# Expert weights of a 32-expert layer: the last two of six pieces issued on ScalarE's DMA queue

## The chip, the cores and the metric

The kernel runs on one core of a Trainium2 chip. The metric is the device time of one execution in microseconds. Before the change it is 1278.56 us, the median of three runs (1277.44 to 1279.23).

## The reference

The reference is one decoder block on 256 tokens of width 1024, in float32: two attention mixers, a mixture of experts, and a gated embedding at the end. Only the mixture of experts matters here. Each token picks 4 of 32 experts, and every expert has its own weights:

```python
gu = xe @ w1[e] + b1[e]                     # w1[e]: 1024 x 2048
gate = jnp.minimum(gu[:, :D_FF], SWIGLU_LIMIT)
lin = jnp.clip(gu[:, D_FF:], -SWIGLU_LIMIT, SWIGLU_LIMIT)
act = (lin + 1) * gate * jax.nn.sigmoid(SWIGLU_ALPHA * gate)
return act @ w2[e] + b2[e]                  # w2[e]: 1024 x 1024
```

The rows are then weighted and summed per token. w1 and w2 of one expert are 8 MB and 4 MB, so 32 experts are 384 MB that have to come from HBM once.

## The kernel before

The two mixers, the router and their loads take about the first 300 us. Then the kernel visits the experts in order, one visit per expert, with up to 64 tokens each (a second pass, `rest`, exists for experts with more than 64 tokens and does not run on these inputs).

**The ring.** The weights of an expert come in six pieces of 2 MB, each one DMA into its own sixth of the SBUF tensor `ring`: pieces 0 to 3 are w_e1 (`UP = 4`), pieces 4 and 5 are w_e2. Each is 128 partitions of 16 KB. There is one copy of the ring, so piece i of expert e+1 can be loaded only when TensorE has used piece i of expert e. `load(eng, e, i, signal)` issues one (line 298 for w_e1, line 300 for w_e2) and its landing is counted in `piece[i]`.

**TensorE** (`expert_pe`) does per visit: four bias matmuls (L335), 16 matmuls for each of pieces 0 to 3 (L341), `scatter` of the expert before (8 matmuls, L326, which need `out_ready`), two transposes (L349), `gather` of the next expert's tokens (48 small matmuls, L317), four transposes of the activation (L356), and 16 matmuls for each of pieces 4 and 5 (L365). After each piece it adds one to `pieces_used`.

**ScalarE** (`expert_act`) does four small operations per visit: a sigmoid (L378), two copies of transposes (L380, L382), and, when `pieces_used` says that piece 5 is used, the copy of the output to `oe` (L384), which signals `out_ready`. **VectorE** (`expert_dve`) does the clamps and products.

**SyncE** (SP) issues every load. Its program is in order: expert 0's six pieces are issued before the router is done; then, for experts 1 to 31 and pieces 0 to 5, it waits until `pieces_used` has reached the piece in that slot and issues the next one. After that it issues the five stores of the output.

Engines wait for each other only through these semaphores; nothing else orders the loads but the in-order program of SP and the one DMA queue that it fills.

Of the kernel before, what the change touches and what calls it, by code (L numbers as in the profile page):

```python
# [33 lines left out]
NE, TOPK, DFF = 32, 4, 1024  # L34
# [7 lines left out]
PIECES = 6  # L42
UP = 4
# [51 lines left out]
def block_kernel(nc, io, out):  # L95
    ctx = ExitStack()
    with ctx:
# [3 lines left out]
        def sem(name):  # L101
            return ctx.enter_context(nc.semaphore(name))
# [146 lines left out]
        piece = [sem(f"piece{i}") for i in range(PIECES)]  # L249
# [33 lines left out]
        def expert_sems(tag):  # L283
            names = ("pieces_used", "s_ready", "sel_ready", "xe_ps", "xe_ready", "gc_ready", "lin_ready", "glu_ready", "sig_ready",
                     "act_ready", "at_ps", "at_ready", "wst_ps", "ws_ready", "wst_ready", "out_ready")
            return {n: sem(f"{n}_{tag}") for n in names}
# [5 lines left out]
        first = dict(s=expert_sems("a"), piece=piece, col=0, visits=NE)  # L292
        rest = dict(s=expert_sems("b"), piece=[sem(f"piece_b{i}") for i in range(PIECES)], col=NE, visits=(ROUNDS - 1) * NE)

        def load(eng, e, i, signal):

            if i < UP:
                eng.dma_start(ring3[:, i, :].rearrange("p (r n) -> p r n", r=RUN), w1[e, i]).then_inc(signal[i], 16)
            else:
                eng.dma_start(ring3[:, i, :].rearrange("p (r n) -> p r n", r=RUN2), w2[e, i - UP]).then_inc(signal[i], 16)  # L300
# [72 lines left out]

        def expert_act(sc, a):
            s = a["s"]
            with sc.Fori(0, a["visits"]) as it:
                sc.wait_ge(s["gc_ready"], it + 1)
                nc.scalar.activation(sg, gc, ACT.Sigmoid, scale=ALPHA).then_inc(s["sig_ready"], 1)  # L378
                sc.wait_ge(s["wst_ps"], it + 1)
                nc.scalar.copy(wST, ps[3][:, 0:TT * P]).then_inc(s["wst_ready"], 1)  # L380
                sc.wait_ge(s["at_ps"], it + 1)
                nc.scalar.copy(actT.rearrange("p j t -> p (j t)"), ps[3][:, :]).then_inc(s["at_ready"], 1)  # L382
                sc.wait_ge(s["pieces_used"], it * PIECES + PIECES)
                nc.scalar.copy(oe, ps[2][:, :]).then_inc(s["out_ready"], 1)  # L384

        def expert_dve(ve, a):
            s, col, d = a["s"], a["col"], nc.vector
# [47 lines left out]
        with nc.Block() as block:  # L435
            @block.sync
            def _(sp):
# [49 lines left out]
                sp.wait_ge(hp_ready, 2)  # L487
                sp.dma_start(wple_g[:, 0:2], w_gate[:, 0:2]).then_inc(ld_ple_gate, 16)
                with sp.Fori(1, NE) as e:
                    for i in range(PIECES):  # L490
                        sp.wait_ge(first["s"]["pieces_used"], e * PIECES - PIECES + (i + 1))
                        load(sp, e, i, piece)
                n_max = largest(sp)
# [14 lines left out]
            def _(pool):  # L508
# [50 lines left out]
                for u in range(8):  # L559
                    _, t, j = UNITS[u]  # L560
                    n = P * (t + 1)
                    o = P * (1 - t)
                    if u >= 2:
                        pool.wait_ge(s_log, u - 1)
                    g.tensor_tensor(Bd[u % 2][:, :, 0:n], bias[:, 8 + 2 * j:10 + 2 * j, o:o + n], bm(selm[:, t, 0:n], 2),
                                    ALU.add).then_inc(bd_ready, 1)
                    if u == 7:
                        pool.wait_ge(n_var, 6)
                        rsqrt(ckr[0:NCMP, 0:2], ckr[0:NCMP, 2:4], 1.0 / DH, n_rs)
# [9 lines left out]
            def _(sc):  # L579
# [189 lines left out]
                a.copy(WT, ps[4 + k % 2][0:NE, 0:SEQ]).then_inc(t_ev, 1)  # L769
                n_max = largest(sc)  # L770
                expert_act(sc, first)
                with sc.If(n_max > SLOTS):
                    expert_act(sc, rest)
# [13 lines left out]
            def _(ve):  # L787
# [8 lines left out]
                def norm_sq(n):  # L796
                    _, o, h, _, _ = NORMS[n]
                    ve.wait_ge(z_ev, 2 * (NORM_CHUNK[n] + 1))
                    src = z[:, :, o:o + h * DH]
                    ch(d.tensor_tensor(sq[:, :, 0:h * DH], src, src, ALU.mult))  # L800
                    d.tensor_reduce(r16[:, :, 0:h], sq[:, :, 0:h * DH].rearrange("p t (h e) -> p t h e", h=h), AX.X, ALU.add).then_inc(n_var, 1)
# [648 lines left out]
```

## Time and profile before

| what | value |
|---|---|
| median of three runs | 1278.56 us |
| the profiled execution | 1279.72 us |
| its span | 1277.8 us |
| TensorE busy | 1162.4 us (91%) |
| VectorE busy | 282.9 us (22%) |
| ScalarE busy | 211.2 us (17%) |
| moved by DMA | 448.08 MB, mean 351 GB/s |
| loads of the ring | 192 of 2048 KB |

The span is the time from the first to the last instruction; the profiled execution's own time is 1.9 us longer. All durations in the rows come from this one execution. Engines in the rows: PE is TensorE, PEld its weight loads, DVE VectorE, ACT ScalarE, POOL GpSimd, SPq the DMA-issuing instructions of SyncE. Times in the rows are microseconds from the start of the span unless marked otherwise.

### The profile page before, as it was taken

The page shows a single profiled execution, that of the slowest core. Times are in us where ns is not written, and L with a number is a line of the kernel's source. Part 1 is how long each engine was busy: PE and PEld are TensorE (multiplying, and loading weights), DVE is VectorE, ACT ScalarE, POOL GpSimd, SP SyncE. Part 2 cuts the span into 40 slices and gives each one's busy share as a digit, 9 for nine tenths or more (in the row PEclk, how much of TensorE's full clock was granted, in tenths as well). Part 3 has the DMA queues.
Part 4 walks back from the last instruction along what each step waited for, and adds up shares of the span by engine and source line. Part 5 has one row for each costly group of instructions (what it writes and reads, how often), then busy time and mean ns, then how long its engine had stood idle before and what let it go on. Part 6 is the DMA issues. An engine that isn't in the chain of part 4 may idle for free.

```text
span 1277.8 us, 15921 instructions
## 1 busy us (share of the span) xinstructions
PE 1162.4 (91%) x6386; PEld 481.4 (38%) x6386; DVE 282.9 (22%) x791; ACT 211.2 (17%) x431; POOL 34.1 (3%) x49
## 2 busy tenths in 40 slices
PE   7999999998999999888899899999898998999988
PEld 4455544444334333333333333333333333333334
DVE  1473534273112111111111111111111121111112
ACT  2223434112111111111111111111111111111111
POOL 2121100000000000000000000000000000000000
PEclk9999999996999999999999999999999999999999
DMA  9835040980999999999999999999999999999950
GB/s 292 297 132 184 14 132 4 395 311 18 404 429 428 428 429 429 428 428 429 429 429 428 428 429 429 428 428 428 430 429 428 428 429 429 429 428 428 430 238 33
DMA packets 51149, 448.08 MB, mean 351 GB/s; under 512 B 9250, under 2 KB 11911, under 8 KB 26455
## 3 DMA queue, kind: packets, MB, share of 16 engines
q1 hardware_dynamic: 49678, 442.24, 83.2%
q0 software_dynamic: 1264, 5.27, 1.2%
q10 hardware_dynamic: 184, 0.29, 0.1%
q8 instruction: 13, 0.21, 0.1%
q14 instruction: 10, 0.07, 0.0%
HBM read 446.71 MB, written 4.22 MB: 353 GB/s over the span
## 4 chain that ended last, share of the span: by engine, by line
DMA 57%; PE 39%; DVE 2%; ACT 1%; issue 1%; SPq 0%; ACTq 0%; POOL 0%; DVEq 0%
DMA ring<-in_w_e 56%; PE ps L341 12%; PE ps L1173 7%; PE ps L1255 5%; PE ps L365 2%; PE ps L1396 2%; PE ps L1286 2%; PE ps L1219 2%; PE ps L1246 1%; PE ps L1343 1%; PE ps L326 1%; PE ps L1227 1%; PE ps L317 1%; DVE oT L1006 1%; DMA oT<-in_b_e 0%
## 5 line engine op out<-in xcount | busy, mean ns | idle before, releaser
L341 PE MATMUL ps<-ring,wbuf 128*64 128x512 f32 x2048 | 464.4, 598 | 67.5 <-DMA ring<-in_w_e 67.0
L341 PEld LDWEIGHTS ps<-ring,wbuf 128*64 128x64 f32 x2048 | 139.9, 137 | 374.2 <-issue 229.1
L365 PE MATMUL ps<-ring,wbuf 128*64 128x512 f32 x1024 | 226.8, 595 | 21.6 <-ACT wbuf L382 21.6
L416 DVE TENSOR_SCALAR wbuf<-ps 128x512 f32<-128x512 f32 x32 | 22.1, 692 | 748.4 <-PE ps L341 748.4
L365 PEld LDWEIGHTS ps<-ring,wbuf 128*64 128x64 f32 x1024 | 70.7, 137 | 155.6 <-issue 127.9
L378 ACT ACTIVATE wbuf<-wbuf 128x512 f32<-128x512 f32 x32 | 20.2, 630 | 511.3 <-DVE wbuf L416 511.3
L1173 PE MATMUL ps<-wbuf,hT 128*128 128x512 f32 (+2 forms) x224 | 87.2, 549 | 1.0 <-ACT hT L599 1.0
L326 PE MATMUL ps<-wbuf 64*128 64x512 f32 x264 | 65.6, 615 | 0.7 <-ACT wbuf L384 0.7
L1255 PE MATMUL ps<-wbuf,hT 128*128 128x512 f32 x128 | 62.2, 615 | 0.0
L1173 PEld LDWEIGHTS ps<-wbuf,hT 128*128 128x128 f32 x224 | 43.3, 195 | 41.8 <-issue 39.0
L384 ACT COPY wbuf<-ps 128x512 f32<-128x512 f32 x32 | 18.8, 586 | 230.0 <-PE ps L365 230.0
L317 PE MATMUL ps<-misc,gat 128*128 128x64 bf16 x1584 | 53.4, 193 | 0.0
L317 PEld LDWEIGHTS ps<-misc,gat 128*128 128x128 bf16 x1584 | 52.4, 98 | 1.1 <-issue 0.8
L378 ACT ACT_TABLE_LOAD x32 | 41.1, 1283 | 0.8 <-issue 0.3
L326 PEld LDWEIGHTS ps<-wbuf 64*128 64x128 f32 x264 | 22.7, 186 | 43.1 <-issue 41.5
L396 DVE TENSOR_TENSOR wbuf<-ps,misc 128x512 f32<-128x512 f32 x33 | 22.8, 692 | 36.2 <-PE ps L317 36.2
L1255 PEld LDWEIGHTS ps<-wbuf,hT 128*128 128x128 f32 x128 | 23.5, 200 | 19.2 <-issue 18.9
L1286 PE MATMUL ps<-wbuf,oT 128*128 128x512 f32 x64 | 27.9, 593 | 1.0 <-ACT gat L700 1.0
L1396 PE MATMUL ps<-wbuf,ring 128*128 128x512 f32 (+1 forms) x80 | 27.9, 508 | 0.5 <-ACT ring L777 0.5
L674 ACT ACTIVATE ring<-ring 128x128 f32<-128x128 f32 (+1 forms) x48 | 21.5, 448 | 39.8 <-DVE ring L959 39.8
L1306 PE MATMUL ps<-wbuf,hT 128*128 128x512 f32 x64 | 28.0, 592 | 0.0
L948 DVE CUSTOM_DVE_ANT_0 ring<-ps,ring 128x128 f32<-128x128 f32 (+1 forms) x48 | 16.6, 349 | 48.5 <-PE ps L1219 48.4
(234 smaller groups left out, 702.7 us busy)
## 6 DMA issues: line engine op xcount, KB each, us to landing
ring<-in_w_e SPq DMA_DIRECT2D x192, 2048.0 KB, 24.3
wbuf<-in_w_in SPq DMA_DIRECT2D x9, 2048.0 KB, 9.0
wbuf<-in_w_out SPq DMA_DIRECT2D x1, 4096.0 KB, 14.1
rel_rows_repeated<-rel_rows POOLq DMA_DIRECT2D x1, 3072.0 KB, 18.8
wbuf<-in_w_ple_gate SPq DMA_DIRECT2D x1, 3072.0 KB, 17.2
ring<-rel_rows_repeated POOLq DMA_DIRECT2D x1, 2048.0 KB, 10.7
wbuf<-in_w_branch_a SPq DMA_DIRECT2D x2, 1024.0 KB, 9.7
wbuf<-in_w_branch_b SPq DMA_DIRECT2D x1, 2048.0 KB, 17.4
```

The costliest lines, as they stand in the source:

```text
L317: l = mm(O[:, k * SLOTS:(k + 1) * SLOTS], hp[:, q, t, rows_of(k)], S[:, t, :], start=t == 0 and q == 0, stop=t == TT - 1 and q == 2)
L326: l = mm(ps[4 + 2 * t + n][:, :], wST[h, t * P:(t + 1) * P], oe[h, :], start=False, stop=False, skip_group_check=True)
L341: l = mm((G, Lb)[n // 2][(n % 2) * SLOTS:(n % 2 + 1) * SLOTS, :], xeT[:, k, :], ring3[:, i, r * 2 * DFF + n * 512:r * 2 * DFF + (n + 1) * ...
L365: l = mm(O[n * SLOTS:(n + 1) * SLOTS, :], actT[:, r, h * SLOTS:(h + 1) * SLOTS], ring3[:, i, r * DM + n * 512:r * DM + (n + 1) * 512], sta ...
L378: nc.scalar.activation(sg, gc, ACT.Sigmoid, scale=ALPHA).then_inc(s["sig_ready"], 1)
L396: d.tensor_tensor(xeT, ps[2][:, :].rearrange("p (k c) -> p k c", k=KT), bc(gT[:, 16:24], SLOTS), ALU.mult).then_inc(s["xe_ready"], 1)
L1173: l = mm(ps[2 * (c % 2) + t][:, 0:n], hTv[:, k, t * P:(t + 1) * P], wv[:, k, :], start=k == 0, stop=k == KT - 1)
L1219: mm(ps[2 + u % 2][:, 0:2 * n], q[:, j, t * P:(t + 1) * P], k[:, :, 0:n], start=True, stop=True).then_inc(s_ps, 1)
L1255: l = mm(ps[t][:, :], hTv[:, k, t * P:(t + 1) * P], wbuf[:, WBUF[c] * 4096 + k * 512:WBUF[c] * 4096 + (k + 1) * 512], start=k == 0, stop=k ...
L1286: l = mm(ps[2 * (i % 2) + m_][:, :], oTv[:, m_, j, t * P:(t + 1) * P], (wa, wb)[m_][:, j, n:n + 512], start=j == 0, stop=j == 3)
L1306: l = mm(ps[i][:, :], hTv[:, k, t * P:(t + 1) * P], wo[:, k, n:n + 512], start=k == 0, stop=k == KT - 1)
L1396: l = mm(ps[4 + i % 4][:, 0:w_], x3T[:, k, t * P:(t + 1) * P], wple_g[:, k, n:n + w_], start=k == 0, stop=k == KT - 1)
```

## The change

SP's loop over experts 1 to 31 issues pieces 0 to 3 only. Pieces 4 and 5 of expert it+1 are issued by ScalarE in visit `it`, after its wait for the use of piece 5 and ahead of the copy to `oe`. So that the last visit issues nothing, ScalarE's loop runs 31 times and the 32nd visit is written out behind it. The loads of expert 0, and the second pass, stay as they were.

```diff
         def expert_act(sc, a):
             s = a["s"]
-            with sc.Fori(0, a["visits"]) as it:
+
+            def visit(it):
                 sc.wait_ge(s["gc_ready"], it + 1)
...
                 sc.wait_ge(s["pieces_used"], it * PIECES + PIECES)
+
+            def down(it):
                 nc.scalar.copy(oe, ps[2][:, :]).then_inc(s["out_ready"], 1)
 
+            if a is first:
+                with sc.Fori(0, NE - 1) as it:
+                    visit(it)
+                    for i in range(UP, PIECES):
+                        load(sc, it + 1, i, piece)
+                    down(it)
+                visit(NE - 1)
+                down(NE - 1)
+            else:
+                with sc.Fori(0, a["visits"]) as it:
+                    visit(it)
+                    down(it)
...
                 with sp.Fori(1, NE) as e:
-                    for i in range(PIECES):
+                    for i in range(UP):
                         sp.wait_ge(first["s"]["pieces_used"], e * PIECES - PIECES + (i + 1))
                         load(sp, e, i, piece)
```

## Rows read from the trace of the kernel before

**Rows 1.** The span in 40 equal slices: granted TensorE clock, busy share of DMA.

```profile
PEclk9999999996999999999999999999999999999999
DMA  9835040980999999999999999999999999999950
```

**Rows 2.** Page: DMA queue; chain of waits by line; issues of the ring.

```profile
q1 hardware_dynamic: 49678, 442.24, 83.2%
...
DMA ring<-in_w_e 56%; PE ps L341 12%; PE ps L1173 7%; PE ps L1255 5%; PE ps L365 2%; PE ps L1396 2%; PE ps L1286 2%; PE ps L1219 2%; PE ps L1246 1%; PE ps L1343 1%; PE ps L326 1%; PE ps L1227 1%; PE ps L317 1%; DVE oT L1006 1%; DMA oT<-in_b_e 0%
...
ring<-in_w_e SPq DMA_DIRECT2D x192, 2048.0 KB, 24.3
```

**Rows 3.** Timeline of one visit: start, us, operation, [idle before <- releaser].

```profile
704.08 7.09 PE L365 MATMUL ps<-ring,wbuf 128*64 128x512 f32 x32 [0.68 <-ACT wbuf L382]
...
711.22 0.59 ACT L384 COPY wbuf<-ps 128x512 f32<-128x512 f32 x1 [7.19 <-PE ps L365]
...
719.95 3.65 PE L341 MATMUL ps<-ring,wbuf 128*64 128x512 f32 x16 [1.25 <-DMA ring<-in_w_e]
...
724.85 3.65 PE L341 MATMUL ps<-ring,wbuf 128*64 128x512 f32 x16 [1.24 <-DMA ring<-in_w_e]
...
728.43 1.99 PE L326 MATMUL ps<-wbuf 64*128 64x512 f32 x8
...
733.45 7.09 PE L365 MATMUL ps<-ring,wbuf 128*64 128x512 f32 x32 [0.68 <-ACT wbuf L382]
```

**Rows 4.** Timeline of SP's queue: first start, us to the last issue's end.

```profile
319.58 10.61 SPq L298 DMA_DIRECT2D ring<-in_w_e  x4
338.46 3.76 SPq L300 DMA_DIRECT2D ring<-in_w_e  x2
345.76 10.63 SPq L298 DMA_DIRECT2D ring<-in_w_e  x4
364.67 3.76 SPq L300 DMA_DIRECT2D ring<-in_w_e  x2
...
390.87 3.76 SPq L300 DMA_DIRECT2D ring<-in_w_e  x2
```

**Rows 5.** Chain of waits at the loop's start: start, us, what.

```profile
314.52 15.16 PE ps L341 x59
...
342.15 13.73 PE ps L341 x64
```

**Rows 6.** SP's issues from 319 to 331 us: duration ns; then issue to landing.

```profile
L298 SPq DMA_DIRECT2D ring<-in_w_e x4: 332/342/361, 319.6 to 329.9; - x4
...
DMA to landing us min/median/max: 7.7/10.4/13.2
```

**Rows 7.** The same for the issue at 338.5 us.

```profile
DMA to landing us min/median/max: 9.5/9.5/9.5
```

**Rows 8.** Chain of waits at the loop's end.

```profile
1198.51 25.49 DMA ring<-in_w_e
...
1224.04 3.65 PE ps L341 x16
...
1232.65 7.11 PE ps L365 x32
```

**Rows 9.** Stretches: us, busy PE, PEld, DVE, ACT, POOL, PEclk, DMA share, GB/s.

```profile
400.00:700.00 300.00, 270.66 (x1664) 100.08 (x1662) 43.80 (x102) 34.70 (x51) 0.00 (x0) 1.00 1.01 428
1225.00:1230.00 5.00, 5.00 (x31) 1.81 (x27) 2.12 (x4) 0.63 (x1) 0.00 (x0) 1.00 1.02 436
```

**Rows 10.** DMA from 20 to 40 us: packets and rate; then the queues.

```profile
DMA packets 6471, 6.99 MB, mean 350 GB/s; under 512 B 4176, under 2 KB 4192, under 8 KB 6470
...
q1 hardware_dynamic: 5954, 4.72, 75.7%
q0 software_dynamic: 516, 2.25, 29.3%
```

**Rows 11.** Stretches ahead of the loop, columns as in rows 9.

```profile
287.00:289.20 2.20, 0.99 (x5) 0.59 (x4) 1.16 (x3) 1.14 (x4) 0.00 (x0) 0.50 0.85 324
314.00:317.00 3.00, 3.00 (x12) 0.94 (x10) 0.24 (x1) 0.00 (x0) 0.00 (x0) 0.50 0.00 0
```

## The prediction

> **What bounds the kernel now.** I read the slices of the span first: DMA stands at 9 from the 11th slice to the end of the expert loop [rows 1]. The chain of waits gives 56% of the span to the ring's loads, which all go through one hardware queue, q1, and take 24.3 us from issue to landing, five times the time of one piece [rows 2]. The timeline of one visit shows the rhythm: from piece 4's first matmul to the next visit's is 733.45 - 704.08 = 29.37 us, and TensorE idles twice 1.25 us for a piece that has not landed [rows 3]. Pieces land 724.85 - 719.95 = 4.9 us apart; six per 29.37 us make it 4.894 us, or 428.5 GB/s, and the stretch 400 to 700 reads 428 [rows 3, 9]. So the loop is bound by the stream of weights, with about five pieces always queued.
>
> TensorE is not far behind. In the first visits nothing stalls it, and SP's first issue of a visit comes 345.76 - 319.58 = 26.18 us after the one before [rows 4]. From the same rows: pieces 0 to 3 are used up 3.43 us apart (13.73 / 4, [rows 5]), piece 4 is used up 338.46 - 329.86 = 8.6 us after piece 3 (5.15 us of other work, then 3.43), piece 5 3.43 us later, and piece 0 of the next visit 3.87 us after that. A piece that TensorE had to wait for takes 3.65 us [rows 3].
>
> **What the change removes.** SP loses 62 issues of 0.33 us [rows 6]. SP only waits and issues, so this is worth nothing. ScalarE gains them: 0.7 us per visit ahead of the copy to oe. That copy starts at 711.22 and its first user, the scatter, at 728.43 [rows 3]: 17 us of cover. The last visit, where the copy is on the path, issues nothing. The written-out visit costs ScalarE at most a fetch of code, under its 16 us wait for the clamp. All nothing.
>
> **What it moves.** Two things. Piece 4 is issued with piece 5, about 3.5 us later than now, and both stand in a queue of their own, so they share the DMA engines with pieces 0 to 3 and no longer come behind them. I take it that two full queues get half the rate each, since every packet of these loads is 16 KB in both (2048 KB over 128 partitions). The sum of both rates I keep at 4.894 us per piece.
>
> A lone piece lands 7.7 us after its issue [rows 6], so 2.8 us beside its 4.9 us of transfer. I write the schedule with this 2.8 us put in front: a piece issued at t is ready for service at t + 2.8 and lands when its service ends.
>
> *Start.* Piece 3 of expert 1 lands at 329.9 + 13.2 = 343.1 [rows 6]. Now piece 4 is issued at 338.46, before the stream runs dry, and lands at 348.0 [rows 7]. ScalarE issues it when piece 5 is used, at 338.46 + 3.43 = 341.9, ready at 344.7: the engines idle 344.7 - 343.1 = 1.6 us, once. Later they never do, as the table shows. All later landings of the stream as a whole move by 1.6 us.
>
> *Rhythm.* Let A be the moment at which ScalarE's two pieces are ready (piece 5's use + 2.8), and R the transfer time that SP's queue still holds for the expert that comes next. The two pieces need 9.8 us, so 19.6 us at half rate; in that time SP's queue gets 9.8. Piece 3 is the last of R, and all of R is served at half rate, so piece 3 lands at A + 2R. TensorE wants piece 3 at A - 2.8 + 0.44 + 3 x 3.43 = A + 7.9. If it lands later, the visit is late by the difference. By hand, visit after visit:
>
> | expert e | A | R | piece 3 lands | wanted | piece 5 used |
> |---|---|---|---|---|---|
> | 2 | 370.9 | 3.2 | 377.3 | 378.8 | 394.3 |
> | 3 | 397.1 | 6.4 | 409.9 | 405.0 | 425.5 |
> | 4 | 428.3 | 4.6 | 437.5 | 436.2 | 453.0 |
> | 5 | 455.8 | 6.5 | 468.8 | 463.7 | 484.4 |
>
> From expert 3 on, visits of about 31.3 and 27.4 us alternate, 29.37 on average, and SP's queue always holds work when ScalarE's runs empty. The stream keeps its rate; expert 2's end, 394.3, is still that of now (390.87 + 3.43, [rows 4]). The middle of the loop gains and loses nothing.
>
> *End.* Now piece 3 of expert 31 lands at 1224.0 and the stream's last at 1224.0 + 9.8 = 1233.8; TensorE uses piece 5 up at 1232.65 + 7.11 = 1239.76, 6.0 us later [rows 8]. After the change the stream's last landing is 1235.4, but what comes early there is piece 4, and piece 3 comes late. Expert 31 is an odd visit, R = 6.4: A = 1235.4 - 9.8 - 6.4 = 1219.2, piece 3 lands at 1219.2 + 12.8 = 1232.0, is used by 1235.65, then 5.15 and 6.86 us: 1247.7. That is 7.9 us later than now. With the phase of an even visit (R = 4.6) the same steps give 1246.0, 6.2 us.
>
> *TensorE's clock.* Before piece 3 of the last visit TensorE now idles 1232.0 - 1227.1 = 4.9 us instead of 1.24. The granted clock stays 1.00 through the short stalls of now [rows 9], and was 0.50 in 287.0 to 289.2, where TensorE worked 0.99 of 2.2 us [rows 11]. At 0.50 the first 3 us of expert 0's matmuls ran (314 to 317, [rows 11]), and that made 64 matmuls last about 15.2 us in place of 13.73, 1.5 us [rows 5]. The bounds are 0 and piece 3's matmuls all at half clock, 3.4 us. In the middle the loss falls into the slack of the unstalled visits; in the last it counts. I take 1.0 us, somewhat below the row, since one gap in a busy stretch may not lower the clock.
>
> The sum: 1.6 + 6.3 + 1.0 = 8.9 us, 1279.72 -> 1288.6 for the profiled execution, and on the median of the runs, 1.16 us lower, 1287.5 us.
>
> **Trainium skill, where it speaks against this.** The order of landing is the whole effect, so how engines choose between queues matters. *DMA: Bandwidth & Descriptors*, section "Queues, rings and completion order", says that each DMA engine goes round between the queues it has work for and changes only at packets of several descriptors, which may be a whole piece's share. No row here shows two queues of large packets. By that rule pieces alternate whole: R settles at 6.2, piece 3 lands at A + 11.1 in each visit, and the end is 1246.2, 6.4 us late in place of 7.9. It stays within my range.
>
> **Rivals.** (a) *Served in the order of issue, whatever the queue.* The order of issue is that of now, so only the 1.6 us of the start is left: 1280.2 us, no change. For it: SP and ScalarE reach the same engines, and the stream is as full as now. Against it: the rows name separate queues (q1 and q0, [rows 10]). The same page's section "Issuing engines are not separate DMA queues" says that a second issuer saves only the sequencer's time, which read alone is this result. 10%.
>
> (b) *Two queues fill each other's gaps.* Place: the two thirds of each visit (19.6 of 29.4 us) in which both are full. The best stretch of the trace reads 436 GB/s against 428 [rows 9], 1.9%, though so short a window is rounded by 16 KB packets. 910 us of stream (186 x 4.894) x 2/3 x 1.9% = 11.5 us back: 1287.5 - 11.5 = 1276.0, faster. It decides from 1.5% on (8.9 / 607). With half of it, 1281.7. For it: nothing but that row; against it: a DMA share of 1.01 says that the engines already have no gap [rows 9]. 12%, 7 of it faster.
>
> (c) *Two streams disturb each other.* With two queues at work the trace moved 350 GB/s [rows 10], but of packets under 8 KB; that rate for 607 us would cost 135 us (607 x (428/350 - 1)), the far end. One per cent costs 6 us: 1293.6. 10%.
>
> (d) *Half rates as worked out*: 1284.8 (6.2, no clock loss) to 1290.9 (7.9 + 3.4), likeliest 1287.5. 68%.
>
> **How the numbers follow.** This kernel's measurement tells 0.2%, 2.6 us, from no change. (d) and (c) are slower; (a) is the same; of (b) 7 faster, 5 same. I move a little towards the middle for what I have not thought of: faster 0.10, same 0.15, slower 0.75. The range leaves out most of (b)'s faster part and the far part of (c): 1279.0 to 1294.0.
>
> **What would show it.** A new queue on the page with 62 loads, 130 MB. DMA still 9 in all slices and 428 GB/s in 400 to 700. ScalarE's pieces take about 12 us (piece 4) and 22 us (piece 5) from issue to landing. TensorE's waits for the ring gather on piece 3, about 5 us every other visit, and vanish from pieces 1 and 2. The last use of piece 5 at about 1248. Rival (a) would keep piece 3 landing 4.9 us behind piece 2; rival (b) would show over 431 GB/s. A loop that isn't late by 6 to 8 us at its last visit makes the prediction wrong.

## The result and the profile after

The changed kernel takes 1284.68 us, the median of five runs (1282.03 to 1288.86), against 1278.56 us; the ratio is 1.0055 with a 95% interval of 1.0039 to 1.0071. It is slower by 6 to 7 us, beyond the 0.2% that the measurement can tell. A further comparison of the same kernel gave 1.0059 (1.0041 to 1.0076).

These lines of the page of the changed kernel answer to [rows 1, 2]: clock and DMA by slices, the two queues, the costliest group (busy us, mean ns | idle before, releaser), and the issues of the ring.

```profile
PEclk9999999998999899899999899899999999899999
DMA  9835040981999999999999999999999999999940
...
q1 hardware_dynamic: 40750, 312.21, 59.2%
q10 hardware_dynamic: 9112, 130.32, 24.0%
...
L341 PE MATMUL ps<-ring,wbuf 128*64 128x512 f32 x2048 | 474.4, 620 | 52.3 <-DMA ring<-in_w_e 52.3
...
ring<-in_w_e SPq DMA_DIRECT2D x130, 2048.0 KB, 20.3
ring<-in_w_e ACTq DMA_DIRECT2D x62, 2048.0 KB, 14.9
```

The 62 loads have moved to a queue of their own, q10. DMA is as full as before, the median times to landing are shorter (20.3 and 14.9 us, where it was 24.3), and still the kernel is slower. TensorE waits less before the matmuls of pieces 0 to 3 (52.3 us, where it was 67.5) but the same 2048 matmuls take 474.4 us and not 464.4, and the clock shows dips in the loop.

The stream's rate has not changed. The stretch 400 to 700 of the changed kernel, columns as in [rows 9]:

```profile
400.00:700.00 300.00, 271.75 (x1648) 102.40 (x1646) 42.98 (x100) 34.60 (x50) 0.00 (x0) 0.97 1.01 428
```

It is 428 GB/s, as in [rows 9]. So the time was lost at the start or at the end of the loop. To compare executions whose first 315 us differ by some microseconds, I measure the loop from SP's first issue in it to the end of the last L365 matmul. In the kernel before it is 1239.76 - 319.58 = 920.2 us [rows 4, 8].

The chain of waits of the changed kernel at the end:

```profile
1171.98 26.71 DMA ring<-in_w_e
...
1198.73 5.18 PE ps L341 x16
...
1208.86 7.09 PE ps L365 x32
...
1216.38 13.73 PE ps L341 x64
...
1235.07 7.11 PE ps L365 x32
```

SP's first issue in the loop:

```profile
315.93 10.61 SPq L298 DMA_DIRECT2D ring<-in_w_e  x4
```

So the loop is 1242.18 - 315.93 = 926.3 us, 6.1 us longer. Where [rows 8] have a wait for piece 3 of expert 31, this chain has its last wait one visit earlier, for piece 3 of expert 30; from there on TensorE waits for no load (13.73 us for the 64 matmuls of expert 31) and can't catch up. The traced execution's loop began 3.65 us earlier than the one before's, which is why its span is only 2.3 us longer (1280.1 against 1277.8).

The loop's length splits in two, by the bytes moved in the last stretches. First the kernel before, then the changed one:

```profile
1230.00:1235.00 5.00, 4.32 (x64) 2.69 (x62) 1.25 (x2) 0.96 (x2) 0.00 (x0) 1.00 0.32 134
```

```profile
1230.00:1235.00 5.00, 4.39 (x64) 2.91 (x62) 3.36 (x5) 1.57 (x3) 0.00 (x0) 1.00 0.22 92
```

At 428.5 GB/s, 134 x 5 is 1.56 us of stream: it ends at 1231.6, 912.0 us after the first issue. In the changed kernel it ends at 1231.1, after 915.1 us. So 3.1 us are lost in the stream, and the rest, 3.0 us, is that TensorE ends 11.1 us after the stream and not 8.2.

This end of the stream is a reckoning: it takes what is left as moved at the full rate. The last piece lands later than that, by 2.2 us before (at 1233.8) and by 1.2 us in the changed kernel (issue at 1216.7, 15.6 us to landing, 1232.3). Counted to the last landing, as the prediction counts, the loss is 2.2 us in the stream and 3.9 us behind it: TensorE ends 9.9 us after the last landing and not 6.0. The sum is the same; the split is sure to about a microsecond only.

### The profile page after: what moved, and what is told of

It is laid out like the page before. It is cut to its first block, busy times and chain, and to the rows that moved or that the text cites. A ratio compares the mean times of both kernels' runs of the same rounds, so it can differ in the third digit from the quotient of the medians.

```text
span 1280.1 us, 15887 instructions
## 1 busy us (share of the span) xinstructions
PE 1173.8 (92%) x6386; PEld 491.6 (38%) x6386; DVE 282.9 (22%) x791; ACT 209.8 (16%) x430; POOL 34.1 (3%) x49
## 4 chain that ended last, share of the span: by engine, by line
PE 58%; DMA 37%; ACT 2%; DVE 2%; issue 1%; SPq 0%; ACTq 0%; POOL 0%; DVEq 0%
DMA ring<-in_w_e 37%; PE ps L341 22%; PE ps L365 8%; PE ps L1189 7%; PE ps L1271 5%; PE ps L326 2%; PE ps L1412 2%; PE ps L1302 2%; PE ps L317 2%; PE ps L1235 2%; PE ps L1262 1%; PE ps L1359 1%; PE ps L1243 1%; ACT wbuf L383 1%; PE ps L356 1%
## 5 line engine op out<-in xcount | busy, mean ns | idle before, releaser
L341 PE MATMUL ps<-ring,wbuf 128*64 128x512 f32 x2048 | 474.4, 620 | 52.3 <-DMA ring<-in_w_e 52.3
L341 PEld LDWEIGHTS ps<-ring,wbuf 128*64 128x64 f32 x2048 | 151.3, 143 | 355.6 <-issue 280.3
L365 PE MATMUL ps<-ring,wbuf 128*64 128x512 f32 x1024 | 229.0, 596 | 29.2 <-ACT wbuf L383 21.6
L365 PEld LDWEIGHTS ps<-ring,wbuf 128*64 128x64 f32 x1024 | 69.8, 137 | 166.3 <-issue 120.1
## 6 DMA issues: line engine op xcount, KB each, us to landing
ring<-in_w_e SPq DMA_DIRECT2D x130, 2048.0 KB, 20.3
ring<-in_w_e ACTq DMA_DIRECT2D x62, 2048.0 KB, 14.9
```

Of the source, the lines that this page charges most:

```text
L341: l = mm((G, Lb)[n // 2][(n % 2) * SLOTS:(n % 2 + 1) * SLOTS, :], xeT[:, k, :], ring3[:, i, r * 2 * DFF + n * 512:r * 2 * DFF + (n + 1) * ...
L365: l = mm(O[n * SLOTS:(n + 1) * SLOTS, :], actT[:, r, h * SLOTS:(h + 1) * SLOTS], ring3[:, i, r * DM + n * 512:r * DM + (n + 1) * 512], sta ...
```

## The experiments

Each kernel's ratio is to the kernel before on the same chip. "Loop", "stream" and "lag" are from the one traced execution, worked out as above: loop length, first issue to the stream's end by bytes, and from there to TensorE's end. The last column is the time from the last landing of a piece to TensorE's end.

| kernel | ratio (95%) | loop us | stream us | lag us | after last landing us |
|---|---|---|---|---|---|
| before | 1 | 920.2 | 912.0 | 8.2 | 6.0 |
| the change | 1.0055 (1.0039 to 1.0071) | 926.3 | 915.1 | 11.1 | 9.9 |
| after_again | 1.0059 (1.0041 to 1.0076) | 927.7 | 915.0 | 12.7 | 11.2 |
| late_one_queue | 1.0006 (0.9992 to 1.0019) | 922.1 | 914.7 | 7.4 | 6.0 |
| act_in_turn | 1.0046 (1.0030 to 1.0063) | 926.0 | 912.1 | 13.9 | 11.7 |
| tail_on_sp | 1.0053 (1.0034 to 1.0072) | 924.7 | 915.0 | 9.6 | 8.0 |
| tail4_on_sp | 1.0025 (1.0012 to 1.0039) | 922.4 | 915.1 | 7.3 | 6.0 |
| start_on_sp | 1.0058 (1.0043 to 1.0073) | 925.6 | 912.4 | 13.2 | 11.2 |
| start_and_tail4 | 1.0002 (0.9988 to 1.0016) | 921.1 | 912.4 | 8.7 | 6.0 |
| alternate | 1.0015 (1.0003 to 1.0028) | 922.6 | 912.1 | 10.5 | 8.4 |
| filler | 1.0099 (1.0082 to 1.0115) | 930.2 | 917.9 | 12.3 | 10.9 |
| filler_none | 1.0072 (1.0050 to 1.0094) | 927.4 | 915.2 | 12.2 | 10.1 |
| filler_one | 1.0089 (1.0068 to 1.0109) | 927.1 | 915.2 | 11.9 | 9.7 |

Wherever pieces 0 to 5 of the last expert are issued on one queue and TensorE is not late already, its end comes 6.0 us after the last landing, as before the change; wherever they are on two, it comes 8.4 to 11.7 us after it. In tail_on_sp, where TensorE is late already, it is 8.0 us.

**after_again: the changed kernel once more**, with a second trace. Expected were 1.003 to 1.007 of before; measured: 1284.92 us, 1.0059. Neither trace has a stall before the last expert's piece 3. In this one the last long wait is again that of expert 30, and it tells what the clock does at the end:

```profile
1200.59 6.51 PE L341 MATMUL ps<-ring,wbuf 128*64 128x512 f32 x16 [4.14 <-DMA ring<-in_w_e]
```

Up to this wait's end the two traces agree: expert 30's piece 3 lands 882.8 us after SP's first issue in both. Behind it the 16 matmuls take 6.51 us here and 5.18 us in the first trace, 1.3 us more, and no wait for a load follows in either; the loops differ by 1.4 us. So in this pair the lowered clock at the end is paid nearly in full.

**late_one_queue: the lateness without the second queue.**

```diff
                     for i in range(UP):
                         sp.wait_ge(first["s"]["pieces_used"], e * PIECES - PIECES + (i + 1))
                         load(sp, e, i, piece)
+                    sp.wait_ge(first["s"]["pieces_used"], e * PIECES)
+                    for i in range(UP, PIECES):
+                        load(sp, e, i, piece)
```

> SP issues all six pieces as before, but pieces 4 and 5 both only when piece 5 of the expert before is used: the lateness of the change without its second queue. If the time comes from the sharing of two queues (theory 1), only the gap at the start of the stream is left: 1.5 to 3 us more than before, 1280 to 1281.6, and piece 3 of the last expert lands as early as before, ahead of pieces 4 and 5. If the lateness itself costs in every visit or at the end (rival), it is as slow as the change, 1284 to 1286.

Measured: 1279.13 us, 1.0006, a little under the 1280 expected. The trace has the gap: the issues at 328.4 (piece 3) and 340.5 (piece 4) of expert 1, each with its time from issue to landing.

```profile
L298 SPq DMA_DIRECT2D ring<-in_w_e x1: 333/333/333, 328.4 to 328.4; - x1
DMA to landing us min/median/max: 13.2/13.2/13.2
...
L300 SPq DMA_DIRECT2D ring<-in_w_e x1: 333/333/333, 340.5 to 340.5; - x1
DMA to landing us min/median/max: 7.7/7.7/7.7
```

Piece 3 lands at 341.6, piece 4 at 348.2, 6.6 us behind it and not 4.9: a gap of 1.7 us, and the loop is 1.9 us longer. The lateness alone costs about that once, and the timing can't tell it from nothing.

**act_in_turn: the second queue without the lateness.** ScalarE waits for the use of each of the two slots on its own (`it * PIECES + (i + 1)`) and issues each piece at once.

```diff
                     for i in range(UP, PIECES):
+                        sc.wait_ge(s["pieces_used"], it * PIECES + (i + 1))
                         load(sc, it + 1, i, piece)
```

> ScalarE issues pieces 4 and 5, each as soon as its slot is used (piece 4 some 3.5 us earlier than in the change): the second queue without the lateness. Theory 1: no gap at the start (0 to 1 us), but the last expert's piece 3 still lands late, since it shares the engines with pieces 4 and 5: 5 to 8 us more than before, 1284 to 1287, with the stalls on piece 3 as in the change. If the lateness is what costs (rival), 1278 to 1279.5.

Measured: 1282.87 us, 1.0046, under the 1284 expected but far from the rival's 1278 to 1279.5; of the ratio the interval leaves at least 3.8 us. The gap is gone, in the stretch 336 to 341; first this kernel, then the change:

```profile
336.00:341.00 5.00, 5.00 (x28) 1.72 (x26) 0.00 (x0) 1.75 (x2) 0.00 (x0) 1.00 1.02 434
```

```profile
336.00:341.00 5.00, 5.00 (x28) 1.76 (x26) 0.00 (x0) 1.50 (x2) 0.00 (x0) 1.00 0.59 185
```

185 GB/s for 5 us is 2.8 us of stream less than full. But the late end stayed. Its chain:

```profile
1172.25 26.71 DMA ring<-in_w_e
...
1199.01 5.23 PE ps L341 x16
...
1216.71 13.73 PE ps L341 x64
...
1235.40 7.11 PE ps L365 x32
```

It is the picture of the change: the wait for piece 3 of expert 30 and no other behind it. So the second queue, and not the lateness, makes the late end.

**tail_on_sp and tail4_on_sp: the last experts back on SP.** SP issues all six pieces of the last expert (or the last four experts) in order; ScalarE's issues stop before them.

```diff
-                with sp.Fori(1, NE) as e:
+                with sp.Fori(1, 28) as e:
                     for i in range(UP):
...
+                with sp.Fori(28, NE) as e:
+                    for i in range(PIECES):
+                        sp.wait_ge(first["s"]["pieces_used"], e * PIECES - PIECES + (i + 1))
+                        load(sp, e, i, piece)
```

> The change, but for the last expert SP issues all six pieces in order; ScalarE issues pieces 4 and 5 of experts 1 to 30. Theory 1: the end is as before, 6.0 us after the last landing, so only the gap at the start is left: 1.5 to 3.5 us more than before, 1280 to 1282, though 30 of 31 visits still use both queues. If two queues cost a little in each visit (rival: a lower rate, or the lower clock after stalls), it stays at the time of the change, 1284 to 1286.

Measured with one expert: 1283.64 us, 1.0053, where 1280 to 1282 was expected; a miss. Its runs spread from 1278.3 to 1287.4. In the trace expert 31 met no wait for a load. TensorE was late already when it ended expert 30: it had waited 3.1 us for piece 3 of expert 29, whose 16 matmuls then took 6.66 us, and 0.9 us for piece 5 of expert 30. So the end is not lost in the last visit alone: TensorE comes out of each two-queue visit late against the stream by an amount that swings, and since its own work is 26.2 us of the stream's 29.4 [rows 4], one visit on one queue wins back 3.2 us at most.

> As tail_on_sp, but the last four experts' pieces all come from SP in order, ScalarE issues pieces 4 and 5 of experts 1 to 27. Theory, mended after the first four runs: with two queues TensorE runs up to some 8 us behind the stream (piece 3 late, and a lower clock after the stall), and since its own work is 26.2 us of the stream's 29.4 it wins back only 3.2 us per visit, so one visit was too few. With four visits (12.8 us to win back) the end is again 6.0 us after the last landing and only the gap at the start is left: 1280 to 1281.5 (before at 1278.4). Rival, each of the two-queue visits costs a little for good: some 27/31 of the loss stays, 1283 to 1285.

Measured with four experts: 1280.83 us, 1.0025, 3.2 us above before. TensorE ends 6.0 us after the last landing, as with one queue, and the stream's 3.1 us remain, as the mended theory says. The interval (1.5 to 5.0 us) leaves out 27/31 of the change's 7.0 us (6.1), the rival's number, but not by much; start_and_tail4 below decides it.

**start_on_sp and start_and_tail4.** Expert 1's pieces 4 and 5 from SP in turn; the second kernel has this and the last four experts on SP.

```diff
+                for i in range(PIECES):
+                    sp.wait_ge(first["s"]["pieces_used"], i + 1)
+                    load(sp, 1, i, piece)
-                with sp.Fori(1, NE) as e:
+                with sp.Fori(2, NE) as e:
```

> As the change, but expert 1's pieces 4 and 5 come from SP, each in its turn; ScalarE issues those of experts 2 to 31. Theory: the gap at the start is gone, 2 to 3 us, the late end stays: 1281 to 1283.5, ratio 1.002 to 1.004. Rival, the gap plays no part since TensorE is late anyway: 1284 to 1285.

Measured: 1283.36 us, 1.0058. The stream's 3 us are gone (912.4), but the lag is 13.2 us, and the median won nothing that can be told: a miss for the size expected. The trace says otherwise. It ends like that of after_again, with 6.51 us for the 16 matmuls of expert 30 and TensorE's end 11.2 us after the last landing, and its loop is 2.1 us shorter than there. So the gap may well be worth its 2 us here too; with five or six runs of each kernel, and intervals some 4 us wide, the medians can't tell.

> Both at once: expert 1 and the last four experts come wholly from SP, ScalarE issues pieces 4 and 5 of experts 2 to 27, so 26 of 31 visits still use two queues. Theory: nothing is left, 1278 to 1279.5, ratio 0.999 to 1.001. Rival, a cost in each two-queue visit: 26/31 of the loss, 1283 to 1284.

Measured: 1278.10 us, 1.0002. Nothing that can be told is left of the loss, though experts 2 to 27 still come through two queues. Its stretch 400 to 700:

```profile
400.00:700.00 300.00, 272.01 (x1650) 102.54 (x1644) 43.00 (x100) 21.74 (x40) 0.00 (x0) 0.97 1.01 428
```

And the chain of waits at its end:

```profile
1200.42 25.48 DMA ring<-in_w_e
...
1225.95 3.65 PE ps L341 x16
...
1234.56 7.11 PE ps L365 x32
```

The middle has the lowered clock of the change (0.97) and its rate, and costs nothing that can be told; the end has the rhythm of [rows 8]. Against tail4_on_sp the medians give the gap 1280.83 - 1278.10 = 2.7 us, uncertain by about as much, and the traced loops 1.3 us. A cost in each of the 26 two-queue visits would be 26/31 of 7.0, 5.9 us; the interval ends at 2.0. That rival falls.

**alternate: two queues without overtaking.** SP issues pieces 0, 2 and 4, ScalarE 1, 3 and 5, each when its slot is used.

```diff
-                    for i in range(UP):
+                    for i in range(0, PIECES, 2):
                         sp.wait_ge(first["s"]["pieces_used"], e * PIECES - PIECES + (i + 1))
                         load(sp, e, i, piece)
...
+                    for i in (1, 3):
+                        sc.wait_ge(s["pieces_used"], it * PIECES + (i + 1))
+                        load(sc, it + 1, i, piece)
                     visit(it)
-                    for i in range(UP, PIECES):
-                        load(sc, it + 1, i, piece)
+                    sc.wait_ge(s["pieces_used"], it * PIECES + PIECES)
+                    load(sc, it + 1, 5, piece)
```

> The second queue without overtaking: SP issues pieces 0, 2 and 4, ScalarE 1, 3 and 5, each when its slot is used, so that both queues are equally long and pieces land in the order of their use, two at a time. Theory, the loss is the late piece 3 and the gap: neither is there, 0.999 to 1.002 of before, the clock of the loop at 0.99 or above. Rival, two full queues cost in themselves: 1.003 to 1.006.

Measured: 1279.80 us, 1.0015, mean clock 0.991 (0.974 to 0.977 in three of its eleven runs, whose times lie among the others). The timeline of its last visit:

```profile
1219.37 3.65 PE L341 MATMUL ps<-ring,wbuf 128*64 128x512 f32 x16 [1.52 <-DMA ring<-in_w_e]
1223.98 3.65 PE L341 MATMUL ps<-ring,wbuf 128*64 128x512 f32 x16 [0.95 <-DMA ring<-in_w_e]
...
1232.59 7.09 PE L365 MATMUL ps<-ring,wbuf 128*64 128x512 f32 x32 [0.68 <-ACT wbuf L383]
```

The waits are as short as in [rows 3], the clock holds, and the stream has its full length of 912.1 us. Most of the loss is gone with two queues full for nearly the whole loop. The pieces do not land two at a time, as I had expected, but singly, 4.6 to 5.2 us apart: each takes twice its time and the two queues are half a piece out of step. The 1.9 us that stay fit the end: the last expert's piece 3 lands 7.3 us ahead of the last landing and not 9.8, since piece 4 takes half of the rate while piece 3 is still coming, and TensorE ends 8.4 us after the last landing and not 6.0.

**filler: TensorE busy while it waits.** 24 bias matmuls whose output nobody uses, ahead of the wait for piece 3.

```diff
                 for i in range(UP):
+                    if i == UP - 1:
+                        for f in range(24):
+                            mm(T[(f % 2) * SLOTS:(f % 2 + 1) * SLOTS, :], sel, b1p[:, ...], start=True, stop=True)
                     te.wait_ge(a["piece"][i], it * 16 + 16)
```

> The change, with 24 bias matmuls (96 rows, 512 columns, bfloat16, into a bank that nobody reads then) ahead of TensorE's wait for piece 3, about 2.6 us at 0.107 us each, so that it waits busy and not idle. Their output is not used. Theory: the granted clock stays above 0.99 in the loop where it was 0.97, the matmuls behind the wait take 3.65 us and not 5.2 to 6.6, the stalls shrink to 1 us or less; since the stream bounds the middle, only the end changes: -1 to +2 us against the change, 1283 to 1287. Rival, the lower clock is what costs: nearly as fast as before, 1279 to 1281.

Measured: 1288.62 us, 1.0099, slower than the change and above the 1287 expected. Its clock by slices:

```profile
PEclk9999999997999999999999999999999999999999
```

And the timeline of its first issues in the loop:

```profile
318.31 13.21 SPq L298 DMA_DIRECT2D ring<-in_w_e  x4
```

The dips are gone and the 16 matmuls behind the wait took 3.65 us, as expected. But the filler took 2.76 us in every visit, in the first ones too, where nothing hides it: four issues now take 13.21 us and not 10.61 [rows 4], piece 5 is used that much later, the gap at the start grows, and the stream is 5.9 us longer than before. The end of its chain of waits shows the order of landing alone, with the clock at full:

```profile
1206.79 25.92 DMA ring<-in_w_e
...
1232.76 3.65 PE ps L344 x16
...
1241.37 7.11 PE ps L368 x32
```

The last expert's piece 3 lands at 1232.7 and the last piece at 1237.6, 4.9 us later where it was 9.8 before; TensorE, which has the same work to do behind piece 3, ends 10.9 us after the last landing and not 6.0. So the late end is there without a lowered clock, and the clock is not the main cause; its exact price this kernel can't tell.

**filler_none and filler_one: the same in one visit.** TensorE's last two visits are written out behind its loop, without and with the filler in that of expert 30.

```diff
+                with te.Fori(0, NE - 2) as it:
+                    expert_visit(it, False)
+                expert_visit(NE - 2, True)      # False in filler_none
+                expert_visit(NE - 1, False)
```

> The change, with TensorE's last two visits written out behind its loop and nothing else: the control for the next kernel. Both theories: as the change, 1.004 to 1.007 of before.

> As filler_none, with the 24 extra bias matmuls (2.8 us, output unused) in one visit only, that of expert 30, ahead of the wait for piece 3. In the traces so far that visit waits 4 us for piece 3, its 16 matmuls then take 5.2 to 6.5 us in place of 3.65, and everything behind them is on the path to the end. Theory, the lower clock there is paid at the end: those 16 matmuls take 3.65 us, and the kernel is 1.5 to 3 us faster than filler_none. Rival, the lower clock is hidden like that of the middle: no difference (within 1 us).

Measured: 1285.59 us (1.0072) and 1287.86 us (1.0089); the intervals overlap, and neither theory's number came. In the traced execution of filler_one the long wait was that of expert 29 (its 16 matmuls took 6.07 us), so the filler of 2.59 us stood in a visit that had little to wait for. Which of the last visits waits longest differs from execution to execution. The pair is inconclusive on the clock's price at the end; the two traces of the changed kernel, above, say more.

## Why the prediction was right

**The forecast** was 1287.5 us, slower; 1284.7 was measured. The direction, the places and the mechanism held; the end was taken too large and the start and the clock too small, so that the errors cancelled in part, which is luck. One bound was added up wrongly: 1278.6 + 7.9 + 3.4 is 1289.9 and not 1290.9; the range stands without it.

**Removed and added issues, at nothing:** held. ScalarE's issues take 0.34 us each and no chain passes through the copy that they delay.

**Equal shares:** held, closely. In the visit of expert 4 of the changed kernel, the issues of piece 2 and piece 3 on SP's queue and of pieces 4 and 5 on ScalarE's, with their times to landing:

```profile
L298 SPq DMA_DIRECT2D ring<-in_w_e x1: 333/333/333, 402.9 to 402.9; - x1
DMA to landing us min/median/max: 22.0/22.0/22.0
...
L298 SPq DMA_DIRECT2D ring<-in_w_e x1: 333/333/333, 408.5 to 408.5; - x1
DMA to landing us min/median/max: 26.3/26.3/26.3
...
L300 ACTq DMA_DIRECT2D ring<-in_w_e x2: 339/339/339, 420.6 to 421.1; - x2
DMA to landing us min/median/max: 14.0/18.7/23.3
```

Piece 2 lands at 424.9, then piece 3 at 434.8 and piece 4 at 434.6, both 9.8 us later, twice the time of one alone, and piece 5 at 444.4. By my schedule these two take 12.6 and 22.4 us from ScalarE's issue to landing; they took 14.0 and 23.3: its pieces come into service 0.9 to 1.4 us later than I took. From 425 to 434 us, where the two queues share, the packets are:

```profile
q1 hardware_dynamic: 132, 1.92, 50.0%
q10 hardware_dynamic: 128, 1.87, 48.8%
```

That is half each; lined up by their times, the packets fall into 16 streams in which a packet of the one queue follows one of the other almost without exception. This also answers the page of the Trainium skill on *DMA: Bandwidth & Descriptors* ("Queues, rings and completion order"): queues do take turns, but here by single packets of 16 KB and not by whole pieces. The section "Issuing engines are not separate DMA queues" on that page of the Trainium skill holds for the rate (428 GB/s with one or two) and fails as a forecast of no change.

**The start, 1.6 us:** too small. The two landings around the gap show 1.7 us in late_one_queue, but the stream of the change lost 2.2 us to the last landing and 3.1 us by bytes, and taking the gap away was worth 1.3 to 2.7 us. The schedule counted only the late start of piece 4. The kernel before shows another microsecond after its own first start, which I had in front of me and did not carry over: four landings from 7.7 us after 319.58 to 343.1 take 15.8 us, and three pieces are 14.7 [rows 4, 6].

**The middle, nothing:** held, by start_and_tail4. The waits left pieces 0 to 2, as forecast, and stand before piece 3; another 7.5 us in all stand before piece 5, which the forecast did not have. Its rhythm was not the strict alternation of my table. The 32 visits of act_in_turn, of which all ends are in its trace, settle into fives of 26.2, 33.9, 26.2, 28.3 and 32.2 us, 146.8 in sum, five times 29.36; those of the changed kernel swing between 26.2 and 34.0 us without such a pattern.

**The end, 6.3 us:** too large, and the term that was mis-sized most. Behind the last landing the traces have 3.9 us (the change) and 5.2 us (after_again) more than before; without the 1.5 and 2.9 us of the lowered clock, which the forecast has in a term of its own, 2.4 and 2.3 us are left. The step that was off is the one that had the last wait in expert 31's visit, with 4.9 us. In both traces the long wait is expert 30's, and expert 31's visit runs without one and wins back up to 3.2 us. The mechanism was as written, piece 3 late behind pieces 4 and 5.

**The clock, 1.0 us:** its direction was right, its size was a little small, and how often the clock would fall was not foreseen. A row of the changed kernel's timeline:

```profile
434.83 6.54 PE L341 MATMUL ps<-ring,wbuf 128*64 128x512 f32 x16 [3.73 <-DMA ring<-in_w_e]
```

In that trace waits of 0.7 to 2.0 us were followed by 3.65 us for 16 matmuls, and waits of 3.2 to 4.6 us by 5.2 to 6.7 us. The length of the wait alone doesn't decide it: in after_again 5.35 us followed a wait of 2.0 us, and in start_on_sp 3.65 us one of 4.0. In the middle it is hidden. At the end it stands on the chain: the 16 matmuls of expert 30 took 5.18 us, 1.5 more than the 3.65 of [rows 8], and 6.51 us, 2.9 more, in after_again. What it adds to the median remains open.

**Sum:** 1.6 + 6.3 + 1.0 = 8.9 us were forecast; counted to the last landing the trace has 2.2 + 2.4 + 1.5 = 6.1 us, and that of after_again 2.3 + 2.3 + 2.9 = 7.5 us.

**The rivals:** service in the order of issue (a) would have put pieces 3, 4 and 5 4.9 us apart, and they are not. Queues that fill each other's gaps (b) or disturb each other (c) would have moved the 428 GB/s, and nothing did.

**Open:** which visit waits longest at the end varies, and with it, perhaps, the wide spread of the runs of tail_on_sp and filler_none; I have one trace of each and can't show it. Part of every spread comes from ahead of the loop: in the 13 traces SP's first issue in it lies anywhere from 313.4 to 320.6 us.

## What to carry to other kernels

In a stream that is bound by DMA, a second queue moves no more bytes; it changes the order in which they land. What is issued on the empty queue overtakes what waits in the full one, so a second queue should not hold what is needed last. The middle of such a loop forgives it, since the average is the stream's; look at the start, where one late issue empties the engines, and at the end, where the consumer can win back, visit by visit, only the difference between the stream's time and its own.

## What was not expected of the hardware

Two hardware queues took turns by single packets of 16 KB, so evenly that two pieces from different queues, in service together for 9.8 us, landed within 0.2 us of each other. Emptying the engines for one late issue cost 1.9 to 2.2 us by the last landing and 2.7 to 3.1 us by bytes, and not the 1.6 us forecast. And TensorE's clock fell after single waits of 3.2 to 4.6 us in an otherwise busy loop, so that 16 matmuls took 5.2 to 6.7 us in place of 3.65, 11 times in the changed kernel's trace, which showed nowhere in the time of the middle.
